# A two-layer hybrid decoder trunk on one core: the second index's one-hot tile of the expert gate matrix, laid contiguous for each token

## The chip, the cores and the metric

The kernel runs on one core of one Trainium2 chip. The metric is the device time of one execution in microseconds (us), and the time before is the median of three runs. A core has a matrix engine (PE in the profile, with its weight loads as PEld), a vector engine (DVE), a scalar engine (ACT), a general engine (POOL) and a queue that issues the transfers (SP).

## The reference, cut to what matters

The program computes two layers of a decoder trunk. In each layer come a mixer, a cross-attention and an expert part, which is where the change lies. Each of 512 tokens picks, for each of 8 heads, 16 of 128 x 128 experts. The expert's number is a pair of indices (i, j), and the pick carries a gate:

```python
def peer(h, wq, keys, u_tab, v_tab):
    ...
    cand_idx = (i_top[..., 0, :, None] * PEER_NKEYS + i_top[..., 1, None, :]).reshape(...)
    best, pos = lax.top_k(cand, PEER_TOPK)
    idx = jnp.take_along_axis(cand_idx, pos, axis=-1)
    gates = jax.nn.softmax(best, axis=-1)
    ...
    act = jax.nn.gelu(jnp.einsum('bthkd,btd->bthk', u, hh).astype(F32)) * gg
    return jnp.einsum('bthk,bthkd->btd', act.astype(h.dtype), vv)
```

The kernel does not gather expert rows. It makes a dense gate matrix, with one value per expert and token, and then runs all 16384 experts over all tokens and multiplies by the gates. The change is in the stage that makes this matrix.

## The kernel before, in words

A loop over the two layers calls the stages one after another. A stage is a block in which each engine has its own instruction stream, and semaphores order them; no stage begins before the last one has ended. In the expert part the order is: norm, query and scores, `choose_stage` (the top picks, written to `lists`), `expert_gates_stage` (the gate matrix, written to `g_scratch` in device memory) and `experts_stage` (reads it back).

`lists` is a half-precision tile of 128 partitions x 4 x 512. Its partitions are the 128 picks (8 heads x 16) of a token, its last dimension the tokens. Row 0 is index i, row 1 index j, rows 2 and 3 the high and the low part of the gate. For one token the 128 x 128 gate matrix is a product over the picks: the one-hot of j (128 picks x 128 values) is the matrix engine's weights, and the one-hot of i times the gate is what is streamed past them. With the gate in two parts each token takes two matmuls that accumulate, x = 0 and 1.

The stage works in blocks of 16 tokens (BT), each as G = 4 groups of Q = 4 tokens. Four blocks are a chunk of 64 tokens (GCH); there are 8 chunks, so 32 blocks in each layer and 64 in all. For each block the vector engine issues four instructions of 2048 half-precision elements per partition (lines 1601, 1604 and twice 1607):

- `hot_i` = (`ids` equals row 0), after it has waited for the last block's two products;
- `hot_j` = (`ids` equals row 1), into one of two buffers, after the matmuls of two blocks ago;
- `part` = `hot_i` x row 2 and `hot_i` x row 3, into one of two buffers.

In all of these the tiles have the order group, value, token (`[P, G, P, Q]`): for each value 0 to 127 the four tokens of the group lie side by side. `ids` holds each number four times over (line 1591), so that it lies side by side in the same way, and `row(x)` reads four neighbouring tokens from `lists`, again for each value. The matrix engine waits for `hot_j` and for both products and issues 32 matmuls (line 1623). It reads weights and stream at a step of four elements, and writes every fourth column of a bank. The scalar engine copies the 2048 results of the block to `held` (line 1636), and after four blocks SP sends `held` to `g_scratch` (line 1583), 4 MB each time. The stage ends when the last of these transfers has landed. Then SP issues the first transfers of `experts_stage` (lines 1668, 1675, 1684).

Of the kernel before, what the change touches and what calls it, by code (L numbers as in the profile page):

```python
# [21 lines left out]
P = 128  # L22
# [14 lines left out]
GCH = 64  # L37
# [9 lines left out]
ALU = mybir.AluOpType  # L47
# [27 lines left out]
def buffer(nc, name, shape, dtype):  # L75

    return nc.sbuf_tensor(f"{name}_{next(_serial)}", shape, dtype)


@contextmanager  # L80
def stage(nc, *names, weights=None):


    assert len(names) <= len(_pool)
    yield dict(zip(names, _pool))
    with nc.Block() as block:
        @block.sync
        def _(sp):
            sp.sem_clear(range(_pool[0].num, _pool[len(names) - 1].num + 1))
            if weights is not None:  # L90
                sp.sem_clear(range(weights.arrived[0].num, weights.arrived[1].num + 1))
# [54 lines left out]
def tile_at(dram, index):  # L146

    return dram[bass.ds(index, 1)].rearrange("a p n -> (a p) n")


def over_pairs(eng, n, body):


    for p in range(min(2, n)):
        body(p, p, True)
    pairs = n // 2
    if pairs > 1:
        with eng.Fori(1, pairs) as i:
            for p in range(2):
                body(i * 2 + p, p, False)  # L160
    if n > 2 and n % 2:
        body(n - 1, 0, False)
# [1396 lines left out]
def expert_gates_stage(nc, io, lists, psum):  # L1559

    BT, Q = 16, 4
    G = BT // Q
    SPC = GCH // BT
    with ExitStack() as ctx, stage(nc, "iota_in", "iota_made", "hot_i", "hot_j", "weighed", "gate_mm", "gate_copied", "gate_out0", "gate_out1") as s:
        sb = lambda n, sh, dt=F16: ctx.enter_context(buffer(nc, n, sh, dt))
        iota = sb("iota", [P, P], F32)
        ids = sb("ids", [P, P, Q])
        hot_j = [sb(f"hot_j{i}", [P, G, P, Q]) for i in range(2)]  # L1570
        hot_i = sb("hot_i", [P, G, P, Q])
        part = [sb(f"part{i}", [P, 2, G, P, Q]) for i in range(2)]
        held = [sb(f"held{i}", [P, P, GCH], F32) for i in range(2)]
        out_sem = (s["gate_out0"], s["gate_out1"])
        wide = [P, G, P, Q]
        with nc.Block() as block:
            @block.sync
            def _(sp):
                sp.dma_start(iota[:], io["c_iota"]).then_inc(s["iota_in"], 16)

                def store(c, p, first):
                    sp.wait_ge(s["gate_copied"], (c + 1) * SPC)
                    sp.dma_start(tile_at(io["g_scratch"], c), held[p][:].rearrange("p i t -> p (i t)")).then_inc(out_sem[p], 16)
                over_pairs(sp, T // GCH, store)
                for q in out_sem:
                    sp.wait_ge(q, 16 * (T // GCH // 2))

            @block.vector
            def _(v):
                v.wait_ge(s["iota_in"], 16)  # L1590
                v.tensor_copy(ids[:], iota[:].rearrange("p (i t) -> p i t", t=1).broadcast_to([P, P, Q])).then_inc(s["iota_made"], 1)
                v.wait_ge(s["iota_made"], 1)
                every = ids[:].rearrange("p (a i) t -> p a i t", a=1).broadcast_to(wide)

                def make(c, p, first):
                    for k in range(SPC):
                        n, b = c * SPC + k, k % 2
                        row = lambda x: lists[:, x:x + 1, bass.ds(c * GCH + k * BT, BT)].rearrange("p a (g t) -> p g a t", t=Q).broadcast_to(wide)
                        if not (first and p == 0 and k == 0):
                            v.wait_ge(s["weighed"], n * 2)  # L1600
                        v.tensor_tensor(hot_i[:], every, row(0), ALU.is_equal).then_inc(s["hot_i"], 1)
                        if not (first and p == 0 and k < 2):
                            v.wait_ge(s["gate_mm"], n - 1)
                        v.tensor_tensor(hot_j[b][:], every, row(1), ALU.is_equal).then_inc(s["hot_j"], 1)
                        v.wait_ge(s["hot_i"], n + 1)
                        for x in range(2):
                            v.tensor_tensor(part[b][:, x], hot_i[:], row(2 + x), ALU.mult).then_inc(s["weighed"], 1)  # L1607
                over_pairs(v, T // GCH, make)

            @block.tensor  # L1610
            def _(pe):
                def products(c, p, first):
                    for k in range(SPC):
                        n, b = c * SPC + k, k % 2
                        pe.wait_ge(s["hot_j"], n + 1)
                        pe.wait_ge(s["weighed"], n * 2 + 2)
                        if not (first and p == 0 and k < 2):
                            pe.wait_ge(s["gate_copied"], n - 1)
                        for g in range(G):
                            bank = psum[:, 4 * b + g, :].rearrange("p (i t) -> p i t", t=Q)  # L1620
                            for t in range(Q):
                                for x in range(2):
                                    mm = nc.tensor.matmul(bank[:, :, t], hot_j[b][:, g, :, t], part[b][:, x, g, :, t],  # L1623
                                                          start=(x == 0), stop=(x == 1), skip_group_check=True)
                        mm.then_inc(s["gate_mm"], 1)
                over_pairs(pe, T // GCH, products)

            @block.scalar
            def _(a):
                def chunk(c, p, first):  # L1630
                    for k in range(SPC):
                        n = c * SPC + k
                        a.wait_ge(s["gate_mm"], n + 1)
                        if k == 0 and not first:
                            a.wait_ge(out_sem[p], (c - p) * 8)
                        a.activation(held[p][:, :, k * BT:(k + 1) * BT].rearrange("p i (g t) -> p g i t", t=Q),
                                     psum[:, 4 * (k % 2):4 * (k % 2) + 4, :].rearrange("p g (i t) -> p g i t", t=Q), ACT.Copy, scale=1.0 / GSCALE).then_inc(s["gate_copied"], 1)
                over_pairs(a, T // GCH, chunk)
# [276 lines left out]
def expert_layer(nc, m, io, l, sm, psum):  # L1915

    c = COL["norm_ffn"][0]
    with hi_lo(nc, "h", [P, KD, T]) as h:
        with buffer(nc, "lists", [P, 4, T], F16) as lists:
            with buffer(nc, "val", [P, TB, 2 * PH, TOPK], F32) as val, buffer(nc, "idx", [P, TB, 2 * PH, TOPK], U32) as idx:  # L1920
                with ExitStack() as ctx:
                    w_query = Weights(m, two_tiles(nc, ctx), 1, 4, lambda t: tile_at(io["peer_wq"], l * 4 + t))
                    norm_stage(nc, m, m.X, TB, sm[:, c:c + KD], h, psum, w_query)
                    keys_stage(nc, io, l, w_query, h, val, idx, psum)
                choose_stage(nc, m, io, val, idx, lists, psum)
            expert_gates_stage(nc, io, lists, psum)
        experts_stage(nc, m, io, l, h[0], h[1], psum)
# [104 lines left out]
```

## Time and profile before

| | us |
|---|---|
| median of three runs | 5981.69 |
| lowest and highest | 5980.26 and 5982.59 |
| the profiled execution, its own time | 5977.85 |
| its span, first to last instruction | 5975.4 |
| PE busy, DVE busy, ACT busy, POOL busy in the span | 4978.1, 2972.1, 1674.2, 277.2 |

The profile shows one execution. Besides a page with totals, the trace can be asked for groups of instructions by line and shape, for the instructions in order of time, for busy time in given stretches, and for all that reads or writes one tile. A share of busy time over the span averages over stages with different limits, and so the stage of the change is looked at by itself.

### The profile page before, as it was taken

To read this page: it belongs to the slowest core of one execution; us is meant where nothing else is said; L and a number is where in the kernel's file an instruction comes from. 1 tells how busy PE (TensorE), PEld (TensorE's weight loads), DVE (VectorE), ACT (ScalarE), POOL (GpSimd) and SP (SyncE) were. 2 spreads that over 40 slices of the span, in tenths; PEclk is the share of its full clock that TensorE was granted. 3 is DMA by queue.
4 is the path that set the end of the run, shared out by engine and by line. 5 is a ranking of instruction groups with operands and counts; after the bars stand their busy time and mean duration, and the time that the engine had idled before them with its cause. 6 is when DMAs were issued, how large, how long until landed. Compare 5 with 4: busy or idle time off the path is not lost. (4 is left out here: it accounts for less than half of the span.)

```text
span 5975.4 us, 62106 instructions
## 1 busy us (share of the span) xinstructions
PE 4978.1 (83%) x23416; PEld 4119.1 (69%) x23416; DVE 2972.1 (50%) x4645; ACT 1674.2 (28%) x2142; POOL 277.2 (5%) x96
## 2 busy tenths in 40 slices
PE   7755887744799999999987469788357999999998
PEld 6644776543688888888876357666346888888887
DVE  2365243299744444444424642523996444444443
ACT  3322323212423232232233123232123322323232
POOL 0131000021000000000002210000200000000000
PEclk9977998877999999999998779988679999999999
DMA  2101213102633333333220012221025333333332
GB/s 102 46 15 22 92 64 120 50 15 85 235 106 133 113 120 126 112 133 106 81 100 32 15 34 86 92 85 64 1 113 207 129 118 115 130 112 133 105 133 71
DMA packets 166508, 560.22 MB, mean 94 GB/s; under 512 B 12880, under 2 KB 87376, under 8 KB 153936
## 3 DMA queue, kind: packets, MB, share of 16 engines
q1 hardware_dynamic: 166352, 558.18, 26.1%
q8 instruction: 94, 1.54, 0.1%
q14 instruction: 62, 0.51, 0.0%
HBM read 484.73 MB, written 69.21 MB: 93 GB/s over the span
## 5 line engine op out<-in xcount | busy, mean ns | idle before, releaser
L1762 DVE TENSOR_TENSOR X<-psum,X 128x512 f32<-128x512 f32 x512 | 354.2, 692 | 916.4 <-PE psum L1710 912.2
L1710 PE MATMUL psum<-vl,ah 128*128 128x512 f32 x2048 | 797.1, 389 | 0.0
L1710 PE MATMUL psum<-vh,al 128*128 128x512 f32 x2048 | 797.1, 389 | 0.0
L1710 PE MATMUL psum<-vh,ah 128*128 128x512 f32 x2048 | 797.1, 389 | 0.0
L279 DVE TENSOR_TENSOR w_lo<-w,w_hi 128x1024 fp32r<-128x1024 f32 x232 | 282.7, 1225 | 813.2 <-ACT w_hi L274 812.7
L1740 ACT CAST vh<-v 128x1024 fp32r<-128x1024 f32 x256 | 268.5, 1049 | 1130.6 <-PE psum L1710 1130.1
L1698 PE MATMUL psum<-h_lo,uh 128*128 128x512 f32 x2048 | 509.0, 391 | 40.7 <-DVE ul L1753 40.7
L1698 PE MATMUL psum<-h_hi,ul 128*128 128x512 f32 x2048 | 506.9, 390 | 0.0
L1698 PE MATMUL psum<-h_hi,uh 128*128 128x512 f32 x2048 | 505.8, 389 | 0.0
L1698 PEld LDWEIGHTS psum<-h_lo,uh 128*128 128x128 f32 x2048 | 386.4, 189 | 121.5 <-DVE ul L1753 41.3
L1698 PEld LDWEIGHTS psum<-h_hi,ul 128*128 128x128 f32 x2048 | 385.5, 188 | 80.1
L1710 PEld LDWEIGHTS psum<-vh,ah 128*128 128x128 f32 x2048 | 384.5, 188 | 79.7
L1710 PEld LDWEIGHTS psum<-vl,ah 128*128 128x128 f32 x2048 | 384.5, 188 | 79.7
L1698 PEld LDWEIGHTS psum<-h_hi,uh 128*128 128x128 f32 x2048 | 384.5, 188 | 79.7
L1710 PEld LDWEIGHTS psum<-vh,al 128*128 128x128 f32 x2048 | 384.5, 188 | 79.6
L1753 DVE TENSOR_TENSOR ul<-u,uh 128x1024 fp32r<-128x1024 f32 x256 | 313.3, 1224 | 103.7 <-ACT uh L1728 103.7
L1776 DVE TENSOR_TENSOR ge<-ge,gate 128x512 f32<-128x512 f32 x256 | 177.4, 693 | 335.4 <-ACT ge L1744 335.4
L1744 ACT ACTIVATE ge<-psum 128x512 f32<-128x512 f32 x256 | 153.2, 598 | 570.5 <-PE psum L1698 570.5
L1773 DVE TENSOR_TENSOR vl<-v,vh 128x1024 fp32r<-128x1024 f32 x256 | 311.9, 1218 | 0.5 <-ACT vh L1740 0.5
L1623 PE MATMUL psum<-part,hot_j 128*128 128x128 f16 x2048 | 255.4, 302 | 64.1 <-DVE part L1607 56.8
L274 ACT CAST w_hi<-w 128x1024 fp32r<-128x1024 f32 x232 | 241.5, 1048 | 217.5 <-PE psum L264 192.6
L1623 PEld LDWEIGHTS psum<-part,hot_j 128*128 128x128 f16 x2048 | 234.3, 119 | 85.4 <-issue 42.8
(412 smaller groups left out, 6855.2 us busy)
## 6 DMA issues: line engine op xcount, KB each, us to landing
u<-in_peer_u SPq DMA_DIRECT2D x256, 512.0 KB, 3.6
v<-in_peer_v SPq DMA_DIRECT2D x256, 512.0 KB, 4.3
g_scratch<-held SPq DMA_DIRECT2D x16, 4096.0 KB, 11.3
gate<-g_scratch SPq DMA_DIRECT2D x64, 1024.0 KB, 7.3
w<-in_w_fm SPq DMA_DIRECT2D x14, 2048.0 KB, 7.6
w<-in_w_gate SPq DMA_DIRECT2D x12, 2048.0 KB, 7.5
w<-in_peer_wq SPq DMA_DIRECT2D x8, 2048.0 KB, 7.5
w<-in_w_branch SPq DMA_DIRECT2D x12, 1024.0 KB, 4.8
```

The lines of the kernel that those rows point to most:

```text
L274: a.copy(self.shaped(self.hi[q % 2]), self.unit_of(p, q)).then_inc(self.s["hi_done"], 1)
L279: v.tensor_tensor(self.shaped(self.lo[q % 2]), self.unit_of(p, q), self.shaped(self.hi[q % 2]).bitcast(F32), ALU.subtract).then_inc(self.s ...
L1623: mm = nc.tensor.matmul(bank[:, :, t], hot_j[b][:, g, :, t], part[b][:, x, g, :, t], start=(x == 0), stop=(x == 1), skip_group_check=True)
L1698: mm = nc.tensor.matmul(psum[:, r, :], w[r % 2][:, k, :], h[:, k, :], start=(x == 0 and k == 0), stop=(x == 2 and k == KD - 1))
L1710: mm = nc.tensor.matmul(psum[:, 4 + o % 4, :], w[p][:, r, b * P:(b + 1) * P], q[p][:, r, half * W:(half + 1) * W], start=(r == 0 and x == ...
L1740: a.copy(vh[p][:, r, :], vv[r % 2][:]).then_inc(s["v_hi"], 1)
L1744: a.activation(ge[r % 2][:], psum[:, r, :], ACT.Gelu_apprx_tanh).then_inc(s["gelu_done"], 1)
L1753: v.tensor_tensor(fw(ul[par]), u[par][:], fw(uh[par]).bitcast(F32), ALU.subtract).then_inc(s["u_lo"], 1)
L1762: v.tensor_tensor(x, psum[:, 4 + o % 4, :], x, ALU.add).then_inc(s["y_added"], 1)
L1773: v.tensor_tensor(vl[p][:, r, :], vv[r % 2][:], vh[p][:, r, :].bitcast(F32), ALU.subtract).then_inc(s["v_lo"], 1)
L1776: v.tensor_tensor(act, act, gate[p][:, :, r, :], ALU.mult).then_inc(s["gated"], 1)
```

## The change

The tile of the second index changes its order from group, value, token to token, value: the 128 values of a token lie side by side. A new tile `line` holds the numbers 0 to 127 once, in half precision. The comparison now reads `line` again for each of 16 tokens, and each token's j is repeated 128 times. The matmul reads its weights contiguously. `hot_i`, `part`, what is streamed and what is written stay as they are.

```diff
@@ -1567,7 +1567,8 @@
         iota = sb("iota", [P, P], F32)
         ids = sb("ids", [P, P, Q])
-        hot_j = [sb(f"hot_j{i}", [P, G, P, Q]) for i in range(2)]
+        line = sb("line", [P, P])
+        hot_j = [sb(f"hot_j{i}", [P, BT, P]) for i in range(2)]
         hot_i = sb("hot_i", [P, G, P, Q])
@@ -1589,7 +1590,9 @@
                 v.tensor_copy(ids[:], iota[:].rearrange("p (i t) -> p i t", t=1).broadcast_to([P, P, Q])).then_inc(s["iota_made"], 1)
-                v.wait_ge(s["iota_made"], 1)
+                v.tensor_copy(line[:], iota[:]).then_inc(s["iota_made"], 1)
+                v.wait_ge(s["iota_made"], 2)
+                by_token = line[:].rearrange("p (a j) -> p a j", a=1).broadcast_to([P, BT, P])
@@ -1601,7 +1604,8 @@
-                        v.tensor_tensor(hot_j[b][:], every, row(1), ALU.is_equal).then_inc(s["hot_j"], 1)
+                        number = lists[:, 1:2, bass.ds(c * GCH + k * BT, BT)].rearrange("p a t -> p t a").broadcast_to([P, BT, P])
+                        v.tensor_tensor(hot_j[b][:], by_token, number, ALU.is_equal).then_inc(s["hot_j"], 1)
@@ -1620,7 +1624,7 @@
-                                    mm = nc.tensor.matmul(bank[:, :, t], hot_j[b][:, g, :, t], part[b][:, x, g, :, t],
+                                    mm = nc.tensor.matmul(bank[:, :, t], hot_j[b][:, g * Q + t, :], part[b][:, x, g, :, t],
                                                           start=(x == 0), stop=(x == 1), skip_group_check=True)
```

## Rows read from the trace of the kernel before

**Rows 1.** The page, parts 1 and 2: busy time of each engine, and DVE by fortieths.

```profile
PE 4978.1 (83%) x23416; PEld 4119.1 (69%) x23416; DVE 2972.1 (50%) x4645; ACT 1674.2 (28%) x2142; POOL 277.2 (5%) x96
...
DVE  2365243299744444444424642523996444444443
```

**Rows 2.** Busy time by stretch (span; PE, PEld, DVE, ACT, POOL; granted clock; DMA), both layers.

```profile
1416.31:1568.66 152.35, 123.75 (x992) 113.54 (x992) 148.65 (x129) 57.23 (x31) 0.00 (x0) 0.97 0.45 193
4385.98:4538.33 152.35, 123.72 (x992) 113.51 (x992) 148.66 (x129) 57.24 (x31) 0.00 (x0) 0.97 0.45 193
```

**Rows 3.** Instructions in order of time: start, length, engine; the last block of layer one.

```profile
1563.94 3.95 PE L1623 MATMUL psum<-part,hot_j 128*128 128x128 f16 x32 [0.80 <-DVE part L1607]
1564.03 1.23 DVE L1601 TENSOR_TENSOR hot_i<-ids,lists 128x2048 f16<-128x2048 f16 x1
1565.17 1.22 DVE L1604 TENSOR_TENSOR hot_j<-ids,lists 128x2048 f16<-128x2048 f16 x1
1566.31 2.35 DVE L1607 TENSOR_TENSOR part<-hot_i,lists 128x2048 f16<-128x2048 f16 x2
1567.93 1.88 ACT L1636 ACTIVATE held<-psum 128x2048 f32<-128x2048 f32 x1 [2.88 <-PE psum L1623]
1568.71 3.65 PEld L1623 LDWEIGHTS psum<-part,hot_j 128*128 128x128 f16 x32 [1.12 <-DVE part L1607]
1568.72 3.95 PE L1623 MATMUL psum<-part,hot_j 128*128 128x128 f16 x32 [0.82 <-DVE part L1607]
1572.70 1.88 ACT L1636 ACTIVATE held<-psum 128x2048 f32<-128x2048 f32 x1 [2.89 <-PE psum L1623]
```

**Rows 4.** The vector engine's groups by shape, whole span: busy us, mean ns.

```profile
L1607 DVE TENSOR_TENSOR part<-hot_i,lists 128x2048 f16<-128x2048 f16 x128 | 150.7, 1219 | 0.0
L1604 DVE TENSOR_TENSOR hot_j<-ids,lists 128x2048 f16<-128x2048 f16 x64 | 78.0, 1219 | 0.0
L1522 DVE TENSOR_TENSOR hot<-ab,which 128x2048 f16<-128x2048 f16 x16 | 18.8, 1220 | 0.0
L874 DVE TENSOR_TENSOR tsin<-t,nvec 128x2048 f32<-128x2048 f32 x2 | 4.6, 2292 | 0.1
L571 DVE TENSOR_TENSOR mix<-fm,bb 128x2048 f32<-128x2048 f32 x2 | 4.6, 2284 | 0.0
```

**Rows 5.** The same view: one-source instructions, and a reduction that reads at a step.

```profile
L1591 DVE CAST ids<-iota 128x512 f16<-128x512 f32 x2 | 0.9, 427 | 4.9 <-DMA iota<-in_c_iota 4.9
L1071 DVE COPY fm<-fm 128x2048 f32<-128x2048 f32 x2 | 2.5, 1226 | 0.1
L574 DVE COPY qfar<-mix 128x128 f32<-128x128 f32 x8 | 1.8, 220 | 0.0
L1536 DVE TENSOR_REDUCE out<-hot 128x128 f32<-128x2048 f16 x16 | 60.2, 3804 | 0.0
```

**Rows 6.** The stage's first instructions in layer one, in order of time.

```profile
1416.31 0.43 DVE L1591 CAST ids<-iota 128x512 f16<-128x512 f32 x1 [2.47 <-DMA iota<-in_c_iota]
1416.77 1.23 DVE L1601 TENSOR_TENSOR hot_i<-ids,lists 128x2048 f16<-128x2048 f16 x1
...
1421.55 13.22 PE L1623 MATMUL psum<-part,hot_j 128*128 128x128 f16 x96 [8.62 <-DVE part L1607]
...
1427.05 1.89 ACT L1636 ACTIVATE held<-psum 128x2048 f32<-128x2048 f32 x1 [13.54 <-PE psum L1623]
```

**Rows 7.** Line 1623 alone, matmuls and weight loads by stretch; last but two the granted clock.

```profile
1423.50:1424.50 1.00, 1.00 (x7) 1.00 (x6) 0.50 0.00 0
1424.50:1425.50 1.00, 1.00 (x8) 1.00 (x7) 0.73 0.00 0
1425.50:1426.50 1.00, 1.00 (x11) 0.98 (x10) 1.00 0.00 0
```

**Rows 8.** PE in order of time in the mixer of layer one.

```profile
293.09 3.84 PE L603 MATMUL psum<-mix 128*128 128x128 f32 x32 [2.81 <-DVE mix L560]
299.72 3.84 PE L603 MATMUL psum<-mix 128*128 128x128 f32 x32 [2.79 <-DVE mix L560]
```

**Rows 9.** PE alone by stretch, over the bursts of rows 8; granted clock after the count.

```profile
288.00:300.00 12.00, 6.40 (x55) 1.00 0.00 1
```

**Rows 10.** Eight 512-column matmuls in order of time, in the stage behind.

```profile
1599.75 1.98 PE L1698 MATMUL psum<-h_lo,uh 128*128 128x512 f32 x8
```

## The prediction

> **What bounds the kernel now.** I read the page first. The matrix engine is busy for 83% of the span and the vector engine for 50% [rows 1], which would suggest that a change for PE's sake is worth more than one that burdens DVE. But the same rows show two places where DVE's digit is 9, and one of them is slices 9 and 10 of the forties: the stretch near 1420 to 1570 us, the stage of the change. So the stage was read by itself. In each layer its DVE work takes 152.35 us, from the start of the cast to the point where the last block's matmuls can start, and in it DVE is busy for 148.65 us and PE for 123.75 [rows 2]. The two layers agree to 0.01 us.
>
> The order in time says the same. From one `hot_i` to the point where PE starts on its block come 4.7 us of DVE instructions with no idle time shown before any of them; PE does its 32 matmuls in 3.95 us, and then idles 0.80 to 0.82 us until DVE's second product is there [rows 3]. ACT needs 1.88 us a block and idles 2.9. So DVE sets the pace of the whole stage: 152.35 / 32 = 4.76 us a block, 64 blocks in all. PE is on the path only behind the last block of a layer: its 3.95 us, ACT's 1.88 us and the last transfer follow DVE's end. Nothing of the next stage's work overlaps this one, so what DVE's stream grows by here, the kernel grows by.
>
> **The change, part by part.**
>
> *The comparison `hot_j`.* It is the same count, 2048 half-precision elements for each partition, 64 times. What changes is the order in which its operands are read. The tile `line` is read in 16 runs of 128 neighbours, and the output is one contiguous run; but j is one element repeated 128 times. Now the instruction takes 1219 ns, as do the products and another 16 comparisons in half precision, all with neighbours in every operand [rows 4]. Two-operand instructions of the same 2048 elements in single precision take 2284 to 2292 ns [rows 4]; one of these, line 874, multiplies a column repeated along 64 positions by a short row read over and over, as the new comparison does. The difference, 1073 ns for 2048 elements, is half a nanosecond for each: half precision gets two elements where single gets one. I take this to come from two neighbours fetched together, because only the size of the element differs. A repeated element has no neighbour to be fetched with it, so I expect the rate of the single-precision rows, 2292 ns.
>
> Against this stands one row. The cast to `ids` reads each number four times over and still makes 512 elements in 427 ns [rows 5], about the doubled rate. But it has one source in single precision, and a plain single-precision copy of 2048 elements has the doubled rate too, 1226 ns [rows 5]. So one-source instructions get it in another way, in which repeating costs nothing. That is no evidence that two half-precision operands would still get theirs.
>
> The Trainium skill has a rule on this that speaks against the change ("Vector Engine (DVE) Microarchitecture Reference", section 5.1, Performance modes): the paired mode wants every operand's innermost step to be plus or minus one, and one element read 16 times as either source of a two-source instruction with 2-byte operands was measured at the single rate. By that rule the sum is the one below; were it wrong here, the sum would be that of the first rival. No row of this trace shows such an instruction.
>
> The bounds are thus 1219 ns (nothing lost) and 2292 ns; I take the upper, nearest in count, operands and pattern. The price is (2292 - 1219) ns x 64 = 68.7 us, all on the path: `hot_j` stands between `hot_i` and the products in DVE's own stream, each instruction starts when the one before is nearly done, and there is no idle time to take it up. A block goes from 4.76 to 5.83 us. With 2284 ns it would be 68.2 us.
>
> *Who waits for that.* `part` is made behind `hot_j`, so both of PE's waits end 1.07 us later in each block. PE's idle time grows from 0.8 to about 1.9 us, ACT's alike. DVE's waits on the matmuls of two blocks ago and on the last products are met earlier than now. SP's transfers leave one each 23.3 us instead of 19.0 and have more room. Nothing else is late.
>
> *The tile `line`.* One more copy, of 128 elements, in front of the first `hot_i` of each layer, which now waits for both. The nearest row is a copy of 128 elements at 220 ns [rows 5]; the 512-element cast takes 430 ns, and `hot_i` starts 0.46 us after the cast does [rows 6]. So 0.15 to 0.45 us a layer; I take 0.2, 0.4 in all.
>
> *The weights.* They are read contiguously instead of at a step of four. This takes no instruction away, and what it saves lies under DVE's stream, except behind the last block of a layer. A burst of 32 matmuls now takes 3.95 us [rows 3]. The nearest row is the mixer's burst, also 32 matmuls of 128x128 with contiguous weights, in single precision: 3.84 us [rows 8]. The far end is a matmul that costs only its columns: 512 columns take 1.98 / 8 = 0.25 us [rows 10], so 128 take 0.06, and a burst about 2.0 us. The gain is 0.1 to 2.0 us a layer, so 0.2 to 4.0 in all. I take the near end, 0.2, since the streamed operand and the written bank keep their step. It can't be below nothing by any row here.
>
> *Sum.* 68.7 + 0.4 - 0.2 = 68.9 us. The profiled execution took 5977.85 us (span 5975.4) and would take 6046.8; the median of the runs is 3.84 us above it, so 5981.69 + 68.9 = 6050.6 us.
>
> **The rivals.**
>
> *A, not slower: the comparison keeps its 1219 ns.* The engine would pair elements even where one source stands still, as the cast of [rows 5] gets its doubled rate while repeating. DVE's stream then grows by 0.4 us, PE's saving stays hidden but for 0.2 to 4.0 us, and the result is 5981.69 + 0.4 - 0.2 = about 5982 us, at best 5978. It decides the sign: below some 1.4 us for a comparison the kernel is within 0.2% of before. Against it is the argument on neighbours. Chance 0.08, and 0.01 more that something here makes it faster by over 0.2%, for which no row speaks since PE's saving is at most 4 us.
>
> *B: more than the single rate.* The reduction that reads 2048 half-precision elements at a step takes 3804 ns [rows 5], far above one element a nanosecond, so a half-precision read pattern can cost more. At that price: 64 x (3804 - 1219) = 165 us, 6147 us. Against it: `line` and the output are contiguous and j stands still, so nothing is fetched from afar, and line 874 pays nothing for the like. Chance 0.03.
>
> *C: the clock.* With PE busy 3.95 of 5.83 us instead of 3.95 of 4.76, the granted clock could fall from 2.4 to 1.2 GHz. The stage's first burst shows the price: PE starts at 1421.55 and ACT is let go at 1427.05, 5.50 us, of which some 3.5 are at 0.50 [rows 6, 7]. The 2.0 us at full clock hold 16 matmuls at 3.95 / 32 us, so the other 16 took 3.5 us, and a burst at the low clock takes 7.0 us, above DVE's 5.83. PE would set the pace: 64 x (7.0 - 4.76) = 143 us, 6125 us. Against it: the mixer has bursts of 3.84 us every 6.6 us with 2.8 us of idle time between them, and the clock stays at 1.00 [rows 8, 9]. Chance 0.03.
>
> **How the numbers follow.** The forecast has 0.85. About its value: the term of the comparison from 68.2 to 68.9 us, `line` from 0.3 to 0.9, the tail from 0 to -4.0, together 6046 to 6051; the profiled execution stands 3.8 us from the median, so 4 us are added at either end. One block at the low clock in each layer would add 2 x 1.2 us, which the upper end takes in. The range is 6042 to 6058 and leaves out the rivals, 0.15, and a twentieth of the forecast. About 0.2% (12 us) is what a measurement of this kernel can tell from no change. Slower by over 0.2%: 0.85 + 0.03 + 0.03 = 0.91; within: 0.08; faster: 0.01.
>
> **What would show it.** In the profile after: the comparison of line 1608 at about 2290 ns, x64; the stage's DVE stretch near 187 us a layer, with DVE still without idle time; PE's idle time before a burst near 1.9 us at a clock of 1.00; all other stages unchanged. If the comparison reads 1219 ns, the argument on neighbours is wrong and so is the forecast. If it reads 2290 and the total grew by much less, the stage was not bound by DVE. If a burst falls well below 3.84 us, the tail was mis-sized.

## The result, and the profile after

The changed kernel's first four runs had a median of 6041.86 us (6038.54 to 6050.77), against 5980.98 us for the kernel before (5980.18 to 5982.59): a ratio of 1.0104, with an interval of 1.0086 to 1.0121. It is slower, as forecast, by 60.9 us where 68.9 were forecast. The profiled execution took 6050.77 us, 72.9 more than the profiled one of before. Two later series of the same kernel (below) had medians of 6051.47 and 6049.90 us, with ratios of 1.0118 (1.0103 to 1.0133) and 1.0113 (1.0096 to 1.0129). The forecast was 6050.6 us.

The stage of the change, by stretch, from the start of the cast to `ids` to the start of the last burst of 32 matmuls (as in [rows 2]; the columns are the stretch, its length, PE, PEld, DVE, ACT, POOL busy, then granted clock and transfers):

```profile
1417.31:1604.57 187.26, 133.27 (x993) 124.41 (x993) 182.91 (x130) 58.19 (x31) 0.00 (x0) 0.90 0.37 157
4424.53:4611.79 187.26, 133.22 (x993) 124.38 (x994) 182.90 (x130) 58.19 (x31) 0.00 (x0) 0.90 0.37 157
```

Each layer's stage grew from 152.35 to 187.26 us, by 34.91, and the two layers again agree. Twice that is 69.8 of the 72.9 us. DVE's busy time grew alike, from 148.65 to 182.91. The granted clock fell from 0.97 to 0.90, and to this I come back.

The vector engine's groups of the whole span (busy us, mean ns, then idle time before them), beside [rows 4]; the last line is `hot_i` in the kernel before:

```profile
L1611 DVE TENSOR_TENSOR part<-hot_i,lists 128x2048 f16<-128x2048 f16 x128 | 150.7, 1219 | 0.0
L1608 DVE TENSOR_TENSOR hot_j<-line,lists 128x2048 f16<-128x2048 f16 x64 | 146.2, 2285 | 0.0
L1604 DVE TENSOR_TENSOR hot_i<-ids,lists 128x2048 f16<-128x2048 f16 x64 | 78.4, 1225 | 8.6 <-DVE part L1611 2.1
...
L1601 DVE TENSOR_TENSOR hot_i<-ids,lists 128x2048 f16<-128x2048 f16 x64 | 78.4, 1226 | 7.4
```

Only one group has changed its duration: `hot_j`, from 1219 to 2285 ns. The others still take what they took. The idle time is nothing before `hot_j` and `part` and 8.6 us in all before `hot_i` (7.4 in the kernel before), in two stages of 187 us. This is what a bound engine looks like.

One block late in layer one, in order of time (start, length, engine), beside [rows 3]:

```profile
1587.12 3.87 PE L1627 MATMUL psum<-part,hot_j 128*128 128x128 f16 x32 [2.16 <-DVE part L1611]
1587.13 1.22 DVE L1604 TENSOR_TENSOR hot_i<-ids,lists 128x2048 f16<-128x2048 f16 x1
1588.28 2.28 DVE L1608 TENSOR_TENSOR hot_j<-line,lists 128x2048 f16<-128x2048 f16 x1
1590.48 2.35 DVE L1611 TENSOR_TENSOR part<-hot_i,lists 128x2048 f16<-128x2048 f16 x2
...
1592.89 5.41 PE L1627 MATMUL psum<-part,hot_j 128*128 128x128 f16 x32 [1.90 <-DVE part L1611]
1592.97 1.23 DVE L1604 TENSOR_TENSOR hot_i<-ids,lists 128x2048 f16<-128x2048 f16 x1
```

From `hot_i` to `hot_i` it is now 5.84 us; in [rows 3] a block is 4.78 us, from burst to burst. The burst of matmuls itself got faster, 3.87 us for 3.95, and waits longer, 1.9 us and more for 0.8. The burst of 5.41 us is one at a lowered clock, to which I come back as well.

### The profile page after: what moved, and what is told of

Same layout as the page of the kernel before. It is cut to its first block and busy times, and to the rows that moved or that the text cites. A ratio compares the mean times of both kernels' runs of the same rounds, so it can differ in the third digit from the quotient of the medians.

```text
span 6048.4 us, 62108 instructions
## 1 busy us (share of the span) xinstructions
PE 5004.7 (83%) x23416; PEld 4145.7 (69%) x23416; DVE 3041.1 (50%) x4647; ACT 1673.4 (28%) x2142; POOL 276.9 (5%) x96
## 5 line engine op out<-in xcount | busy, mean ns | idle before, releaser
L1627 PE MATMUL psum<-part,hot_j 128*128 128x128 f16 x2048 | 274.2, 322 | 114.7 <-DVE part L1611 71.8
L1627 PEld LDWEIGHTS psum<-part,hot_j 128*128 128x128 f16 x2048 | 255.9, 129 | 133.3 <-DVE part L1611 65.1
L1777 DVE TENSOR_TENSOR vl<-v,vh 128x1024 fp32r<-128x1024 f32 x256 | 311.9, 1219 | 0.5 <-ACT vh L1744 0.5
```

Of the source, the lines that this page charges most:

```text
L1627: mm = nc.tensor.matmul(bank[:, :, t], hot_j[b][:, g * Q + t, :], part[b][:, x, g, :, t], start=(x == 0), stop=(x == 1), skip_group_check= ...
L1777: v.tensor_tensor(vl[p][:, r, :], vv[r % 2][:], vh[p][:, r, :].bitcast(F32), ALU.subtract).then_inc(s["v_lo"], 1)
```

## The experiments

**The same kernel again, twice.** No edit.

> The changed kernel once more, unchanged, for a second profile and more times. In the first four times one stood at 6050.8 us and three at 6038.5 to 6044.0, and the profiled one is the slow one: its stage accounts for 69.8 us of its growth. If the lower times come from the stage (a shorter DVE stream), a profile of a lower run shows the stage below 187 us a layer. If they come from elsewhere, the stage is 187.3 us again and some other stretch is up to 12 us shorter than in the first profile. I expect the second, and a median near 6042 us.

The four times were 6050.48 to 6053.83 us, median 6051.47. The stage took 187.28 us in layer one, from the cast at 1419.96 to the last burst at 1607.24.

> The changed kernel a third time. Its first four times had a median of 6041.9 us, the next four 6051.5 us, though two profiles show the same stage lengths. I expect a median near 6051 us again. If a time near 6040 us is the one profiled, the stage should still take 187.3 us a layer, and the missing 10 us should show in another stretch.

Median 6049.90 us (6045.82 to 6051.17), and the stage was 187.29 us. In three profiles of the changed kernel the stage thus has one length, to 0.03 us. None of them is of an execution near 6040 us, so the second half of either expectation was not tested. Single runs of the kernel before have the same habit: one stood at 5970.01 and one at 5969.77 us beside medians of 5980.5 and 5980.7. I can't say where those 10 us go. The median near 6042 us that was expected of the first repetition did not come; the one near 6051 us that was expected of the second did.

**The number stored twice.** Is it the repeated element that costs the doubled rate, or the order by token?

The edit against the changed kernel, in extracts:

```diff
+        twice = sb("twice", [P, T, 2])
+                v.tensor_copy(twice[:], lists[:, 1, :].rearrange("p (t c) -> p t c", c=1).broadcast_to([P, T, 2])).then_inc(s["iota_made"], 1)
+                in_pairs = [P, BT, P // 2, 2]
-                by_token = line[:].rearrange("p (a j) -> p a j", a=1).broadcast_to([P, BT, P])
+                by_token = line[:].rearrange("p (a j c) -> p a j c", a=1, c=2).broadcast_to(in_pairs)
-                        number = lists[:, 1:2, bass.ds(c * GCH + k * BT, BT)].rearrange("p a t -> p t a").broadcast_to([P, BT, P])
+                        number = twice[:, bass.ds(c * GCH + k * BT, BT), :].rearrange("p t (a c) -> p t a c", a=1).broadcast_to(in_pairs)
-                        v.tensor_tensor(hot_j[b][:], by_token, number, ALU.is_equal).then_inc(s["hot_j"], 1)
+                        v.tensor_tensor(hot_j[b][:].rearrange("p t (j c) -> p t j c", c=2), by_token, number, ALU.is_equal).then_inc(s["hot_j"], 1)
```

> Each token's j is stored twice side by side in a small tile (one more copy of 1024 elements a layer), and the comparison is written as 16 x 64 x 2, so that the innermost step of every operand is one; the output is still contiguous for each token. If a repeated innermost element is what costs the doubled rate, the comparison is back at 1219 ns and the kernel at 5981 + 0.4 + 2 x 0.7 (the copy) = about 5983 us. If the order by token costs it, the comparison stays at 2285 ns and the kernel near 6043 us.

Median 5983.14 us, a ratio to before of 1.0005 (0.9996 to 1.0014). The group of `hot_j` in its trace:

```profile
L1611 DVE TENSOR_TENSOR hot_j<-line,twice 128x2048 f16<-128x2048 f16 x64 | 78.0, 1219 | 0.7 <-PE psum L1630 0.7
```

The tile it writes and the weights that PE reads are those of the changed kernel, and the 1219 ns are back. So the order by token costs this instruction nothing, and the repeated innermost element costs it all: 68.3 us between this kernel and the second series of the changed one. The Trainium skill's rule that the prediction weighed ("Vector Engine (DVE) Microarchitecture Reference", section 5.1, Performance modes) holds here, with 128 repeats where the page had 16.

**The operands exchanged.**

```diff
-                        v.tensor_tensor(hot_j[b][:], by_token, number, ALU.is_equal).then_inc(s["hot_j"], 1)
+                        v.tensor_tensor(hot_j[b][:], number, by_token, ALU.is_equal).then_inc(s["hot_j"], 1)
```

> The changed kernel with the two operands of the comparison exchanged: the repeated j first, the numbers second. If any operand that repeats its element takes the doubled rate away, the comparison stays at 2285 ns and the kernel near 6051 us. If only the second operand does, it is back at 1219 ns and near 5982 us.

Two runs, 6051.09 and 6051.66 us, and the same duration:

```profile
L1608 DVE TENSOR_TENSOR hot_j<-lists,line 128x2048 f16<-128x2048 f16 x64 | 146.2, 2285 | 0.0
```

Which of the two operands repeats makes no difference.

**Every other block.** Is the growth a plain sum over blocks? Starting from the kernel with the number stored twice:

```diff
-                        number = twice[...]
-                        v.tensor_tensor(hot_j[b][:].rearrange(...), by_token, number, ALU.is_equal)
+                        if k % 2:
+                            (as above, from twice)
+                        else:
+                            (as in the changed kernel, from lists)
```

> In each chunk blocks 0 and 2 compare as the changed kernel does (j repeated 128 times), blocks 1 and 3 with j stored twice. If the growth is one comparison's price in a stream without slack, half of it is left: 32 comparisons x 1.066 us = 34.1 us over the kernel with all of them in pairs (5983.1), 6017.2 us. If the matrix engine, or its clock, had a part in the growth, a block of 5.83 us next to one of 4.77 would show it: the sum then differs from the half by more than 4 us.

Median 6017.47 us (6013.42 to 6021.97), ratio 1.0060 (1.0044 to 1.0077), where 6017.2 were expected. Both prices stand in one trace:

```profile
L1616 DVE TENSOR_TENSOR hot_j<-line,lists 128x2048 f16<-128x2048 f16 x32 | 73.1, 2285 | 0.6 <-PE psum L1635 0.6
L1612 DVE TENSOR_TENSOR hot_j<-line,twice 128x2048 f16<-128x2048 f16 x32 | 39.0, 1219 | 0.0
```

Half of the instructions, half of the growth: no slack in the stage takes up a part of it.

**The vector engine's part alone.** The comparison of the changed kernel, with the weights read at a step of four from the same bytes.

```diff
+                        strided = hot_j[b][:].rearrange("p t j -> p (t j)").rearrange("p (g j t) -> p g j t", g=G, t=Q)
-                                    mm = nc.tensor.matmul(bank[:, :, t], hot_j[b][:, g * Q + t, :], part[b][:, x, g, :, t],
+                                    mm = nc.tensor.matmul(bank[:, :, t], strided[:, g, :, t], part[b][:, x, g, :, t],
```

> The changed comparison, but the matmuls read the same bytes as weights at a step of four, as before (the products are then of the wrong columns). The whole growth should be there: DVE 187.3 us a layer, the kernel within 4 us of the changed one. If contiguous weights gave something back on the path, this is slower than the changed kernel by more than 4 us. The burst of 32 matmuls should be back from 3.88 to 3.95 us.

Median 6051.19 us (6049.21 to 6051.32), beside 6051.47 for the changed kernel in the same series. The whole growth is there without the contiguous weights. The bursts are back at their old length, as these two in order of time show; the second is one at a lowered clock:

```profile
1593.66 3.95 PE L1628 MATMUL psum<-part,hot_j 128*128 128x128 f16 x32 [1.82 <-DVE part L1611]
...
1599.50 5.45 PE L1628 MATMUL psum<-part,hot_j 128*128 128x128 f16 x32 [1.89 <-DVE part L1611]
```

**The matrix engine's part alone.** The comparison of before, with the weights read contiguously.

```diff
+                        contiguous = hot_j[b][:].rearrange("p g j t -> p (g j t)").rearrange("p (t j) -> p t j", j=P)
-                                    mm = nc.tensor.matmul(bank[:, :, t], hot_j[b][:, g, :, t], part[b][:, x, g, :, t],
+                                    mm = nc.tensor.matmul(bank[:, :, t], contiguous[:, g * Q + t, :], part[b][:, x, g, :, t],
```

> The comparison of before, but the matmuls read the same bytes contiguously as weights (products of wrong columns). If contiguous weights save only what lies under the vector engine, the kernel is within 0.1% of before, a burst takes 3.88 us in place of 3.95, and DVE still has no idle time in the stage. If PE were on the path in the stage, it would be faster than before by more than 2 us.

Median 5980.10 us, ratio 0.9999 (0.9990 to 1.0009). A burst, with its idle time and what it waits for:

```profile
1548.62 3.87 PE L1624 MATMUL psum<-part,hot_j 128*128 128x128 f16 x32 [0.90 <-DVE part L1607]
```

What the contiguous weights save in a burst, 0.08 us, comes out as idle time before the next: 0.90 us where it was 0.82 [rows 3]. The weight load's shortest time falls from 111 to 94 ns in this trace, but its median only from 117 to 115, and the burst hardly gains.

**One product moved to POOL.** The stage is bound by the vector engine, so can another engine take a quarter of its work? Starting from the kernel before, with two buffers for `hot_i` and a semaphore of its own for the moved product (in extracts):

```diff
-                        for x in range(2):
-                            v.tensor_tensor(part[b][:, x], hot_i[:], row(2 + x), ALU.mult).then_inc(s["weighed"], 1)
+                        v.tensor_tensor(part[b][:, 0], hot_i[b][:], row(2), ALU.mult).then_inc(s["weighed"], 1)
+            @block.gpsimd
+                        pool.tensor_tensor(part[b][:, 1], hot_i[b][:], gate, ALU.mult).then_inc(s["weighed_lo"], 1)
```

> The kernel before, with the product for the low part of the gate made by POOL beside the vector engine, and two buffers for hot_i. The vector engine keeps three instructions a block, 3.6 us. POOL takes 4.11 us for a half-precision product of this size in the stage before. If the two run side by side, a block takes about 4.1 to 4.2 us in place of 4.76, 64 x 0.6 = 38 us less: 5943 us. If they hold each other up, as POOL and the vector engine seem to where 128 elements took 2355 ns on DVE, a block takes up to 3.6 + 4.1 = 7.7 us and the kernel up to 6169 us. I think the second likelier.

Median 6113.32 us, ratio 1.0223 (1.0206 to 1.0240): slower by 2.2%. One block in order of time:

```profile
1506.23 1.21 DVE L1602 TENSOR_TENSOR hot_i<-ids,lists 128x2048 f16<-128x2048 f16 x1
...
1507.37 1.21 DVE L1605 TENSOR_TENSOR hot_j<-ids,lists 128x2048 f16<-128x2048 f16 x1
1507.62 4.42 POOL L1619 TENSOR_TENSOR part<-hot_i,lists 128x2048 f16<-128x2048 f16 x1 [2.39 <-DVE hot_i L1602]
1508.50 4.62 DVE L1607 TENSOR_TENSOR part<-hot_i,lists 128x2048 f16<-128x2048 f16 x1
...
1513.05 1.21 DVE L1602 TENSOR_TENSOR hot_i<-ids,lists 128x2048 f16<-128x2048 f16 x1
```

DVE's product takes 4.62 us instead of 1.22. It starts while POOL's runs, and ends at 1513.12, 1.08 us after POOL's end at 1512.04. Alone it needs 1.22 us, so it did next to nothing until POOL was done. All 64 of these products take 4.618 to 4.625 us. `hot_j`, which had begun before POOL, keeps its 1.21 us. A block takes 6.82 us, less than the 7.7 of the expectation, because `hot_j` still overlaps POOL's start; 64 x (6.82 - 4.76) = 132 us, and 133 were measured. The Trainium skill says this too ("SBUF — State Buffer", section "SBUF: two separate sides": of a Vector operation with two SBUF inputs and a GpSimd operation that reads SBUF, the one that starts first holds the shared port pair for its whole instruction, and the other is blocked). DVE's 4.62 us agree. That POOL was held in its turn by `hot_j`, with which its record overlaps for 0.96 us, this trace does not show: spans on POOL are rough.

## Why the prediction was right, point by point

*What bounds the stage.* Right. The vector engine's stretch grew by 34.91 us a layer, the kernel by twice that. The two kernels with one part each settle it: DVE's part alone gives 6051.19 us, PE's part alone 5980.10. One reading on the way was wrong: a fortieth of the span is 149.4 us, so slices 9 and 10 [rows 1] are 1195 to 1494 us, and the stage lies in slices 10 and 11, whose digits are 9 and 7. Nothing hung on it, since the stage was then read by itself [rows 2].

*The comparison.* Right in mechanism and size. 2292 ns were forecast, the upper bound and the nearest row; 2285 were measured, so the term is 64 x 1.066 = 68.2 us, the lower of the two figures given. The row that spoke against it, the cast that repeats and still has the doubled rate, was rightly put aside: rival A needed 1219 ns, and only the number stored twice gives them back. The runs show the condition, neighbours in the innermost dimension of every operand; the fetching in twos that I put behind it is not itself seen in any trace. Rival B, a read at 3804 ns, did not come.

*The tile `line`.* The cast takes 220 ns. From the start of `ids` to that of the first `hot_i` it is 0.59 us in layer one (1417.31 to 1417.90) where it was 0.46 [rows 6]: 0.13 us a layer. I had taken 0.2, between 0.15 and 0.45; the true value is just under my lower end, and it weighs nothing.

*The sum inside the stage.* With these sizes the two terms give 68.2 + 0.3 = 68.5 us, and 69.8 were measured. The 1.3 us are idle time of DVE that the sum put at nothing: in each layer the stretch grew by 34.91 us and DVE's busy time by 34.26. A block takes 1.06 to 1.07 us longer than before, but in each layer the 13th, 21st and 29th `hot_i` start some 0.36, 0.13 and 0.13 us later still. They are the same three blocks in all three profiles of this kernel, also in the repetition in which another burst ran at the lowered clock, so the clock does not account for them. What does is open.

*The tail.* From the last burst's start to ACT's copy behind it, it is 3.91 us in layer one (1604.57 to 1608.48) where it was 3.98 (1568.72 to 1572.70). That is 0.07 us a layer, at the near end as taken; the far end of 2.0 us was far off.

*The total.* The profiled execution grew by 72.9 us. The 3.1 us that are not of this stage lie in others whose code is the same: the stage begins 1.0 us later in layer one, and 2.6 us more are added between the two layers' stages. Single executions differ by as much. The first four runs' median, 6041.86 us, is 0.14 us under the low end of my range, since three of them lie at 6038.5 to 6044.0. The two later medians lie within 1 us of the forecast, with a growth over the kernel before in the same series of 71.0 and 68.7 us. That the forecast is so near them owes something to chance, since the sum is 1.3 us short inside the stage and knows nothing of the 3.1 us outside it. The step that was mis-sized is the allowance for what executions differ by, 4 us at either end, taken from three times of before and one profile; single times of either kernel were later seen some 10 us under the median.

*Rival C, the clock.* The fall came, its price did not, and the reason that I gave against the fall was wrong. I had argued that the clock would stay at 1.00, as in the mixer, where bursts with even longer idle times keep it [rows 8, 9]. Those rows are the first two of five such bursts in a row. The fourth fell already in the kernel before, in order of time and by stretch (PE alone), and the fourth of layer two did too:

```profile
312.05 5.47 PE L603 MATMUL psum<-mix 128*128 128x128 f32 x32 [2.33 <-DVE mix L560]
...
312.00:318.00 6.00, 5.47 (x32) 0.72 0.00 0
```

In the stage of the change it did not stay at 1.00 either. Line 1627 alone, by stretch of 6 us (matmuls and weight loads, granted clock, transfers):

```profile
1586.00:1592.00 6.00, 3.87 (x32) 3.57 (x32) 1.00 0.82 350
1592.00:1598.00 6.00, 5.11 (x32) 5.11 (x32) 0.72 0.81 350
```

In each layer 7 of the 32 bursts run at such a lowered clock (behind the first, which begins cold in both kernels) and take 5.4 us instead of 3.87. My 7.0 us were for a burst wholly at 1.2 GHz, and the clock came back within each: in the second stretch it is 0.50 at 1596.00 to 1596.50 and 1.00 at 1597.00 to 1597.50. Since 5.4 us is less than the 5.84 of a block, DVE still sets the pace, and PE starts its next burst mostly with 0.4 us of idle time instead of 1.9. So the fall is real and costs nothing but that cover. Where a block is shorter than the burst the nearest case is in the kernel with every other block: a burst of 5.41 us in a block of 4.78 made the next burst start late, DVE's idle time before `hot_i` stayed at 0.14 us, and the longer block behind took it up. Many such bursts in a row, in blocks under 5.4 us, no run here has.

## What to carry to other kernels

In these runs a two-operand vector instruction in half precision had its doubled rate only while every operand, the repeated one too, had neighbours in its innermost dimension. A value that would be broadcast along the innermost dimension can be stored twice side by side; both orders of the tile then took 1219 ns. Before one layout is traded for another, find the engine that sets the pace of that stage: here PE gained 0.08 us a block under cover, and DVE paid 1.07 us in the open.

## What the runs showed of the hardware that was not expected

The granted clock can fall under bursts of matmuls with idle times of only 2 to 3 us between them, and it does not under every one. Bursts that ran at a lowered clock, of the 31 behind each layer's first (the same number in both layers):

| kernel | from burst to burst, us | idle time of PE, us | lowered |
|---|---|---|---|
| before; PE's part alone; number stored twice | 4.7 to 4.8 | 0.7 to 1.0 | 0 |
| every other block | 4.7 to 4.8 and 5.7 to 5.8 in turn | 0.8 to 1.0 and 1.9 to 2.1 | 3 |
| changed, three profiles; DVE's part alone; operands exchanged | 5.7 to 5.8 | 1.8 to 2.2 | 7 |
| one product moved to POOL | 6.8 | 2.9 to 3.0 | 15 |

The idle times are those behind a burst at full clock, a few late starts left out. With longer idle times more bursts fell, and which ones can differ between executions of one kernel: the 19th burst of layer one in the first profile of the changed kernel, the 20th in the third. The mixer's bursts in single precision fell as well, so the type of the operands is not what decides. What does, no run here tells.

A vector instruction that starts while a POOL instruction of the same kind runs is not slowed in proportion but held: 4.62 us for 1.22, in all 64 blocks.
